# TensorE's order in the stick-breaking steps: the next pair's scores ahead of both running sums

**Profiler page.** How to read it: one execution, slowest core, us unless ns; L and a number is a source line. 1 busy time by engine, 2 the same in 40 slices (tenths; PEclk the granted TensorE clock), 3 DMA queues, 4 the chain that set the end, 5 groups by cost and what they waited for, 6 DMA issues and landing times.

```text
span 1414.4 us, 18710 instructions
## 1 busy us (share of the span) xinstructions
PE 1359.7 (96%) x7413; PEld 1144.7 (81%) x7413; DVE 1004.4 (71%) x1475; ACT 698.5 (49%) x997; POOL 1.2 (0%) x9
## 2 busy tenths in 40 slices
PE   3799999999999999999999999999999999999998
PEld 2688888999877887888888888889987778788886
DVE  5787885587987757777766788766889767667443
ACT  2534443654666447333455434465456654643342
POOL 0000000000000000000000000000000000000000
PEclk9999999999999999999999999999999999999999
DMA  9998985564443544898827899728334355287550
GB/s 335 323 330 288 323 298 178 156 178 150 135 153 134 204 149 163 297 312 297 308 80 244 305 319 317 268 70 239 129 134 170 135 178 181 94 297 234 179 178 30
DMA packets 209927, 300.30 MB, mean 212 GB/s; under 512 B 11911, under 2 KB 145807, under 8 KB 209840
## 3 DMA queue, kind: packets, MB, share of 16 engines
q1 hardware_dynamic: 206872, 296.49, 61.9%
q10 hardware_dynamic: 2968, 2.62, 0.6%
HBM read 298.00 MB, written 1.07 MB: 211 GB/s over the span
## 4 chain that ended last, share of the span: by engine, by line
PE 87%; DVE 5%; ACT 4%; issue 3%; DMA 2%; SPq 0%; DVEq 0%; ACTq 0%
PE ps L1370 25%; PE ps L1372 25%; PE ps L1371 25%; PE ps L1383 2%; PE ps L1555 2%; DMA arena<-in_ada_w 1%; PE ps L1445 1%; PE ps L1527 1%; ACT w_hi L583 1%; PE ps L1766 1%; PE ps L1576 1%; PE ps L1410 1%; DVE x L959 1%; DVE arena L1174 1%; DVE w_lo L875 0%
## 5 line engine op out<-in xcount | busy, mean ns | idle before, releaser
L875 DVE TENSOR_TENSOR w_lo<-w_raw,w_hi 128x2048 fp32r<-128x2048 f32 x204 | 466.3, 2288 | 147.5 <-ACT w_hi L583 147.4
L583 ACT ACTIVATE w_hi<-w_raw 128x2048 fp32r<-128x2048 f32 x204 | 389.8, 1911 | 184.4 <-PE ps L1372 144.9
L1370 PE MATMUL ps<-w_hi,h_hi 128*128 128x512 f32 (+2 forms) x1056 | 407.7, 386 | 9.5 <-DVE h_lo L927 9.5
L1372 PE MATMUL ps<-w_hi,h_lo 128*128 128x512 f32 (+2 forms) x1056 | 400.0, 379 | 0.0
L1371 PE MATMUL ps<-w_lo,h_hi 128*128 128x512 f32 (+2 forms) x1056 | 399.8, 379 | 0.0
L1370 PEld LDWEIGHTS ps<-w_hi,h_hi 128*128 128x128 f32 x1056 | 200.5, 190 | 47.5 <-issue 10.2
L1372 PEld LDWEIGHTS ps<-w_hi,h_lo 128*128 128x128 f32 x1056 | 200.1, 189 | 37.7
L1371 PEld LDWEIGHTS ps<-w_lo,h_hi 128*128 128x128 f32 x1056 | 200.6, 190 | 34.4
L1370 PE MATMUL ps<-w_hi,act_hi 128*128 128x512 f32 x480 | 191.3, 398 | 0.0
L1371 PE MATMUL ps<-w_lo,act_hi 128*128 128x512 f32 x480 | 189.6, 395 | 0.0
L1372 PE MATMUL ps<-w_hi,act_lo 128*128 128x512 f32 x480 | 189.4, 395 | 0.0
(11 more groups left out here) (201 smaller groups left out, 1298.7 us busy)
## 6 DMA issues: line engine op xcount, KB each, us to landing
arena<-in_ada_w SPq DMA_DIRECT2D x52, 1024.0 KB, 7.5
w_raw<-in_w_in SPq DMA_DIRECT2D x104, 512.0 KB, 4.4
w_raw<-in_ffn_w_gate SPq DMA_DIRECT2D x88, 512.0 KB, 3.9
w_raw<-in_ffn_w_up SPq DMA_DIRECT2D x88, 512.0 KB, 5.3
w_raw<-in_ffn_w_down SPq DMA_DIRECT2D x88, 512.0 KB, 4.5
arena<-in_ada_w SPq DMA_DIRECT2D x40, 512.0 KB, 6.4
w_raw<-in_w_branch SPq DMA_DIRECT2D x24, 512.0 KB, 4.6
w_raw<-in_w_out SPq DMA_DIRECT2D x16, 512.0 KB, 4.1
```

Source lines behind the costliest of these rows:

```text
L583: act.activation(w_hi[:, u % RING, :], w_raw[:, u % RAW, :], ACT.Copy).then_inc(hi_ready, 1)
L875: dve.tensor_tensor(w_lo[:, u % RING, :], w_raw[:, u % RAW, :], w_hi[:, u % RING, :].bitcast(F32), ALU.subtract).then_inc(lo_ready, 1)
L1370: pe.matmul(out_, lh, rh, start=first, stop=False, skip_group_check=True)
L1372: return pe.matmul(out_, ll, rh, start=False, stop=last, skip_group_check=True)
```

**Timings so far.**

| what | value |
|---|---|
| median of 3 runs | 1415.23 us (1414.24 to 1416.01) |
| the profiled execution, its own time | 1416.17 us |
| its span in the trace | 1414.4 us |
| TensorE busy (matmuls) | 1359.7 us, 96% |
| VectorE busy | 1004.4 us, 71% |
| ScalarE busy | 698.5 us, 49% |
| chain that ended last: TensorE, VectorE, ScalarE | 87%, 5%, 4% |
| running sums, L1549 + L1550 + L1551 | 11.2 + 6.1 + 6.2 us, 32 matmuls each |
| third branch's scores, L1517 + L1521 | 5.6 + 3.1 us, 32 matmuls each |
| mean granted TensorE clock | 0.991 |

**Computes.**

```python
z = jnp.einsum('bhqd,bhkd->bhqk', qh[:, :, s0:s1], kh[:, :, :s1]) * scale
strict = jnp.arange(s1)[None, :] < jnp.arange(s0, s1)[:, None]
log_keep = jnp.where(strict, jax.nn.log_sigmoid(-z), 0.0)
later = lax.cumsum(log_keep, axis=3, reverse=True) - log_keep
w = jnp.where(strict, jnp.exp(jax.nn.log_sigmoid(z) + later), 0.0)
out = jnp.einsum('bhqk,bhkd->bhqd', w, vh[:, :, :s1])
```

**Patch.** In the steps that begin with jobs 26, 28 and 30, TensorE now does the scores of the pair ahead of both running sums; in all other steps (job 24's among them) the scores stay between the two middles. No other engine's program is changed, and every wait stands with the work it guards.

```diff
                 for n in job_slots(step)[::2]:
                     if 4 <= n:
                         values(l, n - 4)
+                    ahead = 3 * HEADS < n < NJ
+                    if ahead:
+                        fronts(l, n)
                     if 2 <= n < NJ + 2:
                         middle(l, n - 2)
-                    if n < NJ:
+                    if n < NJ and not ahead:
                         fronts(l, n)
                     if 2 <= n < NJ + 2:
                         middle(l, n - 1)
```

**Outcome.** About level: a run takes 0.26% more time than it did.

With the change the kernel takes 1420.24 us, the median of 22 runs (1413.66 to 1422.59), against 1415.37 us before, also of 22 (1413.09 to 1416.35). The ratio is 1.0026, with a 95% interval of 1.0019 to 1.0034: 3.7 us slower, between 2.7 and 4.8. (The two medians lie 4.9 us apart; differences between kernels are taken from the ratios.)

A forecast was written before the change was run, and what follows sets the result against it. The prediction took TensorE to bound the kernel, busy 96% of the span. VectorE's lateness of 1.4 us a layer, in two layers, made 2.8 us, to 1418.0 us, with a range of 1415.4 to 1420.0.

The forecast's parts named there:

- TensorE bounds the kernel, and what it loses at these steps ends at the end: Whole kernel: TensorE is busy 96% of the span; standing at these steps lengthens it unless a later TensorE wait recovers it.
- The scores wait until VectorE has read those of the second job of the older pair: Changed steps: TensorE stands about 0.45 us in the first, about 1.3 us more in the second, nothing in the third.
- The first sum, the add and the exponential slip: First changed step: add and exponential slip about 1.15 us behind the first sums; second: the add slips about 1.4 us.
- TensorE is then 1.8 us late: After the third changed step: TensorE is about 1.8 us late, the third step adding nothing.
- The wait of 1.59 us in the unchanged step takes the difference back: Unchanged step behind: TensorE already waits 1.59 us for VectorE, which comes 1.4 us late; net 1.4 us a layer.
- 2.8 us in all: Both layers: the second shows the same waits, so 2 x 1.4 = 2.8 us, to 1418.0 us.
- The chances: Whole kernel: faster by over 0.2% has 0.04, within 0.2% 0.49, slower by over 0.2% 0.47.
- The other way out: Scores 0.6 to 0.9 us earlier shrink the 1.59 us wait by about 0.8 us a layer: 1413.6 us; no separate chance.

**Why the kernel became slower, and what the prediction had right and wrong.**

**The main cause.** The first running sum of the first changed step (the one that begins with jobs 26/27) comes later, and the rest of the branch follows it. TensorE now does the scores of jobs 26/27 ahead of that sum and waits 0.39 us for them, so VectorE's add behind the sum starts 1.25 us later and ScalarE's exponential 1.26 us later. ScalarE has no gap from there to the next step, VectorE gets its operands from it, and in the next changed step the same happens once more for another 0.3 us. TensorE meets VectorE's lateness in the unchanged step behind the changed ones (middles of jobs 30 and 31), in a wait that it had already: the first sum there starts 37.89 us after the start of the first changed step instead of 36.33. That is 1.56 us a layer, 3.1 us in both, of the 3.7 us measured (2.7 to 4.8).

It was shown by making only that one sum late. With three matmuls of no use ahead of it in the kernel before, and nothing reordered, the add came 1.23 us later, that later sum 1.25 us later in both layers, and the kernel took 1.0025 times as long (1.0013 to 1.0036). Reordering the first changed step alone made that later sum 1.26 us late; reordering only the two others, 0.33 us. Added waits alone, with nothing reordered, made the add 0.40 us late and that later sum 0.42 us. In each of these traces the slip is the lateness of the adds, and not the new standing of TensorE (0.39 us with the first step alone reordered, 0.92 us with the added waits alone).

Point by point:

- **TensorE bounds the kernel, and what it loses at these steps ends at the end.** Right. Between the changed stretch of layer 0 and that of layer 1 lie 632.85 us before and 632.83 after, and behind the second 258.72 and 258.77.
- **The scores wait until VectorE has read those of the second job of the older pair: 0.45 us in the first changed step, 1.3 us in the second, nothing in the third.** Right in kind and place; measured are 0.39, 1.59 and none.
- **The first sum, the add and the exponential slip by 1.15 us in the first step, the add by 1.4 in the second.** Right in kind; measured are 1.25 and 1.54 us.
- **TensorE is then 1.8 us late.** It was 1.49 us late on entering the unchanged step (35.36 us against 33.87), though it had stood for 1.98 us. This step missed a term: the new order is itself shorter on TensorE. The third changed step, which has no wait, went from 9.29 to 9.08 us. It bought nothing, as VectorE ruled in the next step.
- **The wait of 1.59 us in the unchanged step takes the difference back, and VectorE's lateness is the net: 1.4 us a layer.** Right in kind, 1.56 us measured; the wait became 1.66 us.
- **2.8 us in all, 1418.0 us, with 1420.0 us as the upper end.** The slip is 3.1 us, 0.16 us a layer more than forecast. By the ratio the kernel became 3.7 us slower, which from 1415.23 us is 1418.9 us, inside the range; the median as it stands, 1420.24 us, is just above it. The slip alone lies inside the measured 2.7 to 4.8 us, so whether the rest of 0.6 us is anything was not shown. A term that the forecast doesn't have can add to it: TensorE's clock. In the first profiled execution of the change it fell to half speed (0.50) for 3.4 us in that unchanged step, in both layers, and the stretch from the first changed step to the step behind the unchanged one took 53.04 us. In a second profiled execution of the same kernel it did not fall there, and the stretch took 51.41 us: 1.6 us a time. Such stretches lie in every trace at places that the change doesn't touch, too, in differing number, so they move single executions of either kernel; how much more often they come with the change is open.
- **The chances.** A change within 0.2% was given 0.49 and one beyond it 0.47; the measured 0.26% lies beyond, but its interval, 0.19 to 0.34%, holds the bound. The slip alone, 3.1 us, is 0.22%.
- **The other way out: earlier scores let ScalarE and VectorE start the new pair earlier.** It did not happen. ScalarE's exponential of the older pair stands ahead in its program, and it started 1.26 us later, with the scores lying ready. The Trainium skill says so too, in "TensorE: Matmul & The Clock Gate", Part 1: The HAM clock gate, Architectural detail: ScalarE and VectorE work strictly first in, first out. The trace agrees: 2.56 us of idle time on ScalarE, ended by the add. And only in the first changed step were the scores earlier at all (by 0.62 us); in the second and third they started 0.84 and 0.62 us later than before.

**What stays open.** Why the clock falls in some executions. Half speed lies in every trace, in the kernel before from 234, 517, 719, 920 and 1200 us on, each time after 20 us in which TensorE was busy throughout; so a fall needs no standing just ahead of it. For the unchanged step there are these counts. Five profiled executions have a slip of 1.2 us or more and TensorE's wait in that step left empty; half speed lay behind it in 4 of their 10 layers. Two have the same slip with that wait filled with matmuls of no use: 0 of 4 layers. Three with a slip of 0.4 us or less (the kernel before among them, with the same wait of 1.59 us): 0 of 6. Filling only the two waits that the change adds did not keep it away (1 layer of 2, and 1422.24 us). These counts lean towards the wait of the unchanged step together with the slip, but 0 of 4 can be chance at a rate of 4 in 10, and why the kernel before is spared with a wait of the same length was not shown.

Nor do slip and time agree in every kernel. The two kernels with that wait filled came out 1.6 and 2.3 us over before by their ratios (0.1 to 3.0 and 0.6 to 4.1) when their slip is 3.1 us; in both traces the part between the changed stretches was 1.5 us shorter than in the kernel before, as it held one half-speed stretch fewer. The kernel with only the first step reordered came out 4.5 us over (3.0 to 6.2) with a slip of 2.5 us, and the one with the two added waits filled 7.2 us over (5.4 to 9.1) with 3.1 us. That half speed makes up these differences in the executions without a trace was not shown.

**What to carry to other kernels.**

Before moving work of an in-order engine ahead of something, ask who consumes what is pushed back: a result that another engine is about to wait for should go first, even if the work moved ahead is wanted too, since that other engine will not reach it sooner. A wait further down takes back the lateness of TensorE alone (0.9 us of new waits cost 0.4 us), but not that of the engines that end this wait. And count the half-speed stretches of both traces, over the whole span, before putting a difference down to the change: here one more or less was 1.6 us, about half of the slip that the change brought, and the same place had one in one execution and none in the next.

**What the runs showed of the hardware.**

- The half-speed stretches last 3.4 us, or twice that, outside the start and the end of the kernel, and 3.4 us of it cost about 1.6 us. They came behind short standing (1.66 us and 0.38 us with one sum between them) and also after 20 us in which TensorE was busy throughout (at 234 us in the kernel before). The same kernel passed the same place with and without one: 53.04 and 51.41 us. The Trainium skill, "TensorE: Matmul & The Clock Gate", Part 1: The HAM clock gate, tells of such differences between runs of one kernel, there in the number of slow matmuls at a start.
- At 33 to 51 us, where TensorE was busy for 6.70 us of 18 and 7.14 of 18, one execution was granted 0.53 of the clock and another 1.00, and the one at 0.53 was no later for it at the first changed step.
- The times of the change spread from 1413.66 to 1422.59 us over 22 runs, those of the kernel before beside it from 1413.09 to 1416.35. That this is the clock was not shown.
- Two running sums (three matmuls each) one behind the other, with the scores ahead, take TensorE 0.2 us a step less than with the scores between them (9.08 against 9.29 us where nothing waits).
